# The gMLP stage in superblocks of 512 tokens, with u and the mixed values feature-major

## The diff under test

Stage 1 goes over 8 superblocks of 4 tiles. x is transposed in banks of 512 columns (4 tiles of one block of features) and evicted with 8 instructions of 128x512 a superblock, half on ScalarE and half on VectorE. v and the gate stay token-major; u is computed feature-major (w_in as the stationary operand), and so is the mix (vhat as the stationary operand), which makes yaT directly, without transposes of ya. The layernorm's gain and bias become per-partition scalars and one bias tile, its statistics come from bn_stats, and GpSimd multiplies by u where it added the bias before. The matmul groups of v, u, gate and projection rotate over four banks. The order on TensorE in a superblock is: v(i) with the projection of i-1, u(i) with the transposes of i+1, gate(i) with mix(i). The 32 casts are issued by GpSimd ahead of its products 0, 2, 4 and 6 of each superblock. The weights of stage 1 come in the order v, u, gate, projection, with a semaphore each, instead of one for all. In the diff below the removed lines, those of the functions shown above, are left out, as are small helpers.

```diff
...
+            biasT = sb(ph, "biasT", [128, 8, 128])
+            xts = [sb(ph, "xt%d" % i, [128, D]) for i in range(6)]
+            junk = sb(ph, "junk", [128, D], BF16)
+            hTs = [sb(ph, "hT%d" % i, [128, 8, 512], BF16) for i in range(2)]
+            vs = [sb(ph, "v%d" % i, [128, D]) for i in range(4)]
+            vhs = [sb(ph, "vh%d" % i, [128, D], BF16) for i in range(4)]
+            uT = sb(ph, "uT", [128, 8, 512])
+            gas = [sb(ph, "ga%d" % i, [128, D]) for i in range(4)]
+            tm = [sb(ph, "tm%d" % i, [128, 512]) for i in range(2)]
+            yaT = sb(ph, "yaT", [128, 8, 512], BF16)
             mas = [sb(ph, "mas%d" % i, [128, D]) for i in range(2)]
...
             def sp_x(t):
+                if t >= 6:
+                    sp.wait_ge(s_tpe, 8 * ((t - 6) // 4 + 1))
+                sp.dma_start(out=xts[t % 6][:], in_=x_d[rows(t), :]).then_inc(s_xt[t % 6], 16)
 
             def stage1_sp():
                 join([sp], end0)
+                for t in range(4):
+                    sp_x(t)
+                sp.dma_start(out=vs[0][:], in_=wsT_d.rearrange("p g q -> p (g q)")).then_inc(s_c1, 16)
+                for dst, src in ((vs[1], bs_d), (lng, lng_d), (lnb, lnb_d), (bga, bmg_d[:, 0:D])):
                     sp.dma_start(out=dst[:], in_=src).then_inc(s_c1, 16)
+                for i in range(NSB + 1):
+                    if i + 1 < NSB:
+                        for c in range(4):
+                            sp_x(4 * (i + 1) + c)
+                    if i >= 1:
+                        for c in range(4):
+                            t = 4 * (i - 1) + c
+                            sp.wait_ge(s_pd, 2 * t + 2)
+                            sp.dma_start(out=ma_d[rows(t), :], in_=mas[t % 2][:]).then_inc(s_mast[t % 2], 16)
+            def act_xsq(t):
+                act.wait_ge(s_xt[t % 6], 16 * (t // 6 + 1))
+                if t >= 8 and t % 4 == 0:
+                    act.wait_ge(s_xh, t - 4)
+                act.activation(out=junk[:], in_=xts[t % 6][:], func=AF.Square,
+                               accum_out=sx[t // 4 % 2][:, t % 4:t % 4 + 1])._wait_ge(s_xsq, t).then_inc(s_xsq, 1)
+            def act_v(i, j):
+                c, h = divmod(j, 2)
+                act.wait_ge(s_vpe, 8 * i + j + 1)
+                if i == 0 and j == 0:
+                    act.wait_ge(s_bias, 8)
+                if i >= 1 and h == 0:
+                    act.wait_ge(s_vh, 4 * (i - 1) + c + 1)
+                act.activation(out=vs[c][:, half(h)], in_=ps[mm_bank[("v", i, j)]][:],
+                               func=AF.Gelu_apprx_tanh).then_inc(s_va, 1)
+            def act_u(i, f):
+                act.wait_ge(s_upe, 8 * i + f + 1)
+                if i >= 1:
+                    act.wait_ge(s_my, 8 * (i - 1) + f + 1)
+                act.activation(out=uT[:, f, :], in_=ps[mm_bank[("u", i, f)]][:], func=AF.Gelu_apprx_tanh).then_inc(s_ua, 1)
+            def act_hT(i, k):
+                act.wait_ge(s_tpe, 8 * i + k + 1)
+                if i >= 2 and k == 0:
+                    act.wait_ge(s_gpe, 8 * (i - 1))
+                act.activation(out=hTs[i % 2][:, k, :], in_=ps[k % 2][:], func=AF.Identity, bias=B1[:, k, 0:1],
+                               scale=A1[:, k, 0:1]).then_inc(s_hTa, 1)
...
             def stage1_act():
                 join([act], end0)
+                for c in range(4):
+                    act_xsq(c)
+                for k in range(0, 8, 2):
+                    act_hT(0, k)
+                for i in range(NSB):
+                    for j in range(8):
+                        act_v(i, j)
+                        if j < 4 and i + 1 < NSB:
+                            act_xsq(4 * (i + 1) + j)
+                    for f in range(8):
+                        act_u(i, f)
+                        if f % 2 == 0 and i + 1 < NSB:
+                            act_hT(i + 1, f)
+                    for j in range(8):
+                        act_ga(i, j)
+            mm_bank, mm_free = {}, []
+            def pe_mm(kind, i, j, done, at):
+                n = len(mm_free)
+                if n >= 4:
+                    pe.wait_ge(*mm_free[n - 4])
+                mm_free.append((done, at))
+                mm_bank[(kind, i, j)] = 2 + n % 4
+                return ps[2 + n % 4]
+            def pe_T(i, k):
+                q = 8 * i + k
+                if k == 0:
+                    pe.wait_ge(s_xh, 4 * (i + 1))
+                if q >= 2:
+                    pe.wait_ge(s_hTd if k % 2 else s_hTa, q // 2)
+                for c in range(4):
+                    x = pe.transpose(ps[k % 2][:, c * 128:(c + 1) * 128], xts[(4 * i + c) % 6][:, k * 128:(k + 1) * 128],
+                                     ident_f[:])
+                x.then_inc(s_tpe, 1)
+            def pe_v(i, j):
+                c, h = divmod(j, 2)
+                o = pe_mm("v", i, j, s_va, 8 * i + j + 1)
+                if j == 0:
+                    pe.wait_ge(s_hTa, 4 * (i + 1))
+                    pe.wait_ge(s_hTd, 4 * (i + 1))
+                    if i == 0:
+                        pe.wait_ge(s_w1[0], 128)
+                pe_acc(o[:], [(hTs[i % 2][:, k, c * 128:(c + 1) * 128], w1[:, k, 1024 + h * 512:1536 + h * 512])
+                              for k in range(8)]).then_inc(s_vpe, 1)
+            def pe_u(i, f):
+                o = pe_mm("u", i, f, s_ua, 8 * i + f + 1)
+                if i == 0 and f == 0:
+                    pe.wait_ge(s_w1[1], 128)
+                pe_acc(o[:], [(w1[:, k, f * 128:(f + 1) * 128], hTs[i % 2][:, k, :]) for k in range(8)]).then_inc(s_upe, 1)
+            def pe_ga(i, j):
+                c, h = divmod(j, 2)
+                o = pe_mm("g", i, j, s_gd, 8 * i + j + 1)
+                if i == 0 and j == 0:
+                    pe.wait_ge(s_w1[2], 128)
+                pe_acc(o[:], [(hTs[i % 2][:, k, c * 128:(c + 1) * 128], w1[:, k, 2048 + h * 512:2560 + h * 512])
+                              for k in range(8)]).then_inc(s_gpe, 1)
+            def pe_mix(i, g):
+                q = 8 * i + g
                 if g == 0:
+                    pe.wait_ge(s_vh, 4 * (i + 1))
+                    if i == 0:
+                        pe.wait_ge(s_wpa, 16 * 9)
+                if q >= 2:
+                    pe.wait_ge(s_mt, q - 1)
+                for c in range(4):
+                    x = pe.matmul(ps[6 + g % 2][:, c * 128:(c + 1) * 128], vhs[c][:, g * 128:(g + 1) * 128], wsT[:, g, :],
+                                  start=True, stop=True)
+                x.then_inc(s_mpe, 1)
+            def pe_pa(i, j):
+                c, h = divmod(j, 2)
+                o = pe_mm("p", i, j, s_pd, 8 * i + j + 1)
+                if j == 0:
+                    pe.wait_ge(s_my, 8 * (i + 1))
+                pe_acc(o[:], [(yaT[:, k, c * 128:(c + 1) * 128], wpa[:, k, half(h)]) for k in range(8)]
+                       ).then_inc(s_ppe, 1)
 
             def stage1_pe():
                 join([pe], end0)
+                pe.wait_ge(s_c1, 80)
+                pe.wait_ge(s_one, 1)
+                for h in range(2):
+                    pe.matmul(ps[6 + h][:], tm[0][:, 0:128], vs[0][:, half(h)], start=True, stop=True).then_inc(s_rs, 1)
+                for k in range(8):
+                    pe_T(0, k)
+                for i in range(NSB + 1):
+                    for j in range(8):
+                        if i < NSB:
+                            pe_v(i, j)
+                        if i >= 1 and j >= 1:
+                            pe_pa(i - 1, j - 1)
+                    if i >= 1:
+                        pe_pa(i - 1, 7)
+                    if i < NSB:
+                        for f in range(8):
+                            pe_u(i, f)
+                            if i + 1 < NSB:
+                                pe_T(i + 1, f)
+                        for j in range(8):
+                            pe_ga(i, j)
+                            if i == 0 and j == 0:
+                                pe.wait_ge(s_bias, 8)
+                            pe_mix(i, j)
...
+            def dve_xhat(t):
+                if t % 4 == 0:
+                    dve.wait_ge(V.sem, V.n)
+                dve.tensor_scalar(out=xts[t % 6][:], in0=xts[t % 6][:], scalar1=sx[t // 4 % 2][:, 4 + t % 4:5 + t % 4],
+                                  scalar2=None, op0=ALU.mult).then_inc(s_xh, 1)
+            def dve_hT(i, k):
+                dve.wait_ge(s_tpe, 8 * i + k + 1)
+                if i >= 2 and k == 1:
+                    dve.wait_ge(s_gpe, 8 * (i - 1))
+                dve.tensor_scalar(out=hTs[i % 2][:, k, :], in0=ps[k % 2][:], scalar1=A1[:, k, 0:1], scalar2=B1[:, k, 0:1],
+                                  op0=ALU.mult, op1=ALU.add).then_inc(s_hTd, 1)
+            def dve_bn(i, c):
+                dve.wait_ge(s_va, 8 * i + 2 * c + 2)
+                for h in range(2):
+                    V.inc(dve.bn_stats(out=bst[:, c % 2, h, :], in_=vs[c][:, half(h)]))
```

(160 more changed lines are left out.)

173 lines of the change are left out of this document (30 added, 143 removed).

## The computation

```python
h = modulate(rmsnorm(x, norm1_g), sh1, sc1)
u_a, v_a, g_a = parts of h @ w_in                      # 1024 columns each
v = layernorm(gelu(v_a), ln_g, ln_b)
vc = v.reshape(B, L // 128, 128, 8, 128)               # chunks of 128 tokens, 8 groups
mixed = einsum('gpq,bnqgd->bnpgd', w_s, vc) + b_s
y_a = gelu(u_a) * mixed
ma = sigmoid(g_a + b) * (y_a @ w_proj_a)               # stored, read again by the merge
```

## Baseline

| | |
|---|---|
| time of the kernel, median of 3 (lowest to highest) | 4451.99 us (4371.46 to 4712.95) |
| the profiled execution: its time, span of the slowest core | 4390.44 us, 4389.1 us |
| span of the 8 cores | 4330.8 to 4389.1 us |
| mean granted TensorE clock of the core shown | 0.870 |
| busy over the whole span | PE 74%, PEld 37%, DVE 40%, ACT 31%, POOL 15% |
| stage 1, matmuls of the token tiles | from 209 us to 924 us |

### Its profile

How to read it: one execution, slowest core, us unless ns; L and a number is a source line. 1 busy time by engine, 2 the same in 40 slices (tenths; PEclk the granted TensorE clock), 3 DMA queues, 4 the chain that set the end, 5 groups by cost and what they waited for, 6 DMA issues and landing times.

```text
span 4389.1 us, 57249 instructions; the slowest of 8 cores (4330.8 to 4389.1 us)
## 1 busy us (share of the span) xinstructions
PE 3249.9 (74%) x17501; PEld 1613.7 (37%) x17785; DVE 1753.5 (40%) x4861; ACT 1357.5 (31%) x2787; POOL 637.8 (15%) x662
## 2 busy tenths in 40 slices
PE   4677777734766666776766676279999999999990
PEld 4333333311333333333333333234444444444440
DVE  0155555522445545445445443423232232322225
ACT  0044444413444444444444442111111111111113
POOL 1011111110111111111111110022111211121010
PEclk9888888865788888888888887589999999999995
DMA  9689999995433343333333341538878887887749
GB/s 198 195 120 141 140 137 140 137 171 99 74 82 87 91 98 91 85 83 82 83 87 85 83 102 45 194 100 217 249 233 227 230 259 211 225 250 231 208 89 311
DMA packets 198119, 655.07 MB, mean 149 GB/s; under 512 B 18848, under 2 KB 20672, under 8 KB 189504
## 3 DMA queue, kind: packets, MB, share of 16 engines
q1 hardware_dynamic: 106768, 449.78, 31.8%
q0 software_dynamic: 90144, 201.35, 31.4%
q10 hardware_dynamic: 912, 0.28, 0.0%
HBM read 708.76 MB, written 227.28 MB: 213 GB/s over the span
## 4 chain that ended last, share of the span: by engine, by line
PE 61%; DVE 14%; DMA 9%; issue 8%; ACT 4%; POOL 1%; DVEq 1%; SPq 0%; ACTq 0%; another core or an unknown queue 0%; POOLq 0%
PE ps L125 54%; DMA s_xt<-x 4%; PE ps L785 3%; DMA s_wblk<-w_ada 2%; ACT s_hT L345 2%; DVE s_qrot L1128 1%; DVE s_rt L1123 1%; DMA s_xin<-acc_s 1%; DVE s_h2f L1190 1%; PE ps L800 1%; DMA s_xt<-w_out 1%; PE ps L1698 1%; DVE s_rt L1129 1%; DVE s_h2f L1193 1%; DVE s_qrot L1132 1%
## 5 line engine op out<-in xcount | busy, mean ns | idle before, releaser
L125 PE MATMUL ps<-s_w,s_hT 128*128 128x512 bf16 x2725 | 746.0, 426 | 286.6 <-ACT s_hT L345 149.3
L125 PEld LDWEIGHTS ps<-s_w,s_hT 128*128 128x128 bf16 x2832 | 292.4, 108 | 664.7 <-issue 435.8
L125 PE MATMUL ps<-s_xeT,s_wg 128*128 128x512 bf16 x2008 | 482.6, 380 | 9.2 <-issue 7.2
L125 PE MATMUL ps<-s_xeT,s_wu 128*128 128x512 bf16 x2007 | 482.5, 380 | 8.9 <-issue 6.8
L125 PE MATMUL ps<-s_wd,s_hTm 128*128 128x512 bf16 x1997 | 450.4, 379 | 21.2 <-DVE s_hTm L1778 18.5
L1778 DVE TENSOR_TENSOR s_hTm<-ps,s_sg 128x512 bf16<-128x512 f32 x256 | 177.1, 692 | 660.8 <-PE ps L125 533.2
L1001 ACT ACTIVATE s_PT<-ps 128x512 bf16<-128x512 f32 x632 | 349.0, 599 | 284.9 <-PE ps L785 284.8
L1750 ACT ACTIVATE s_sg<-ps 128x512 f32<-128x512 f32 x256 | 152.1, 597 | 911.9 <-PE ps L125 869.7
L125 PEld LDWEIGHTS ps<-s_xeT,s_wu 128*128 128x128 bf16 x2048 | 200.4, 98 | 252.5 <-issue 12.8
L125 PEld LDWEIGHTS ps<-s_xeT,s_wg 128*128 128x128 bf16 x2048 | 200.9, 98 | 249.0 <-issue 9.2
L125 PEld LDWEIGHTS ps<-s_wd,s_hTm 128*128 128x128 bf16 x2048 | 196.6, 98 | 249.8 <-issue 26.0
(11 more groups left out here) (215 smaller groups left out, 4297.1 us busy)
## 6 DMA issues: line engine op xcount, KB each, us to landing
s_stg<-w_exp_gate SPq DMA_DIRECT2D x128, 1024.0 KB, 9.5
wu_s<-w_exp_up POOLq DMA_DIRECT2D x32, 2048.0 KB, 24.1
wd_s<-w_exp_down POOLq DMA_DIRECT2D x32, 2048.0 KB, 24.0
s_wu<-wu_s SPq DMA_DIRECT2D x32, 2048.0 KB, 12.1
s_wd<-wd_s SPq DMA_DIRECT2D x32, 2048.0 KB
s_xt<-x SPq DMA_DIRECT2D x64, 512.0 KB, 10.5
s_wblk<-w_ada SPq DMA_DIRECT2D x12, 2048.0 KB, 10.5
ma_s<-s_mas SPq DMA_DIRECT2D x32, 512.0 KB, 11.7
```

The costliest lines, as they stand in the source:

```text
L125: inst = pe.matmul(out, l, r, start=(i == 0), stop=(i == n - 1))
```

## On the chip

Slower: a run takes 0.67% more time than it did.

The changed kernel took 4403.17 us (median of 5 runs, 4397.21 to 4413.43); the kernel before took 4371.46, 4374.44 and 4381.17 us. In some executions of any kernel here the cores of one die run at a lower clock and the time is some per cent longer, as in two more of the kernel before (4451.99 and 4712.95 us), and the ratios leave these out. The ratio is 1.0067, 95% interval [1.0042, 1.0092]. So the kernel is 0.7% slower, where a gain of 60 us was forecast, and the time lies just above the range of 4240 to 4400 us.

What follows compares the result with a forecast made beforehand. The prediction took stage 1's DMA queue as the bound, at 20 to 21 us a tile: draining 30 to 90 us earlier, 60 off the profiled 4389 gave 4325 us, range 4240 to 4400; 4240 if the queue isn't the limit.

Steps and rivals of the forecast that it cites:

- a gain of 60 us: Whole kernel: the queue drains some 30 to 90 us earlier, so 60 us off the profiled 4389 us, 4325.
- the DMA floor: Stage 1: DMA engines moving 3 MB a tile, casts plus x and ma, allow no less than 20 to 21 us.
- What the change does to the arithmetic: Stage 1: TensorE alone would allow 16.6 us a tile, 5.6 less; 180 us less some 30 leaves 150.
- The way from the queue to stage 2: Stage 1's end: stage 2's weights queue behind the casts; stage 2 starts at 1016 us, last projection ends at 924.
- The late start of the casts: Stage 1's first superblock: it starts its casts late, about 40 us.
- the way to slower: Stage 1: four casts in one burst hold GpSimd's issue; a superblock takes 100 us, not 89: 4480 us; slower 0.08.

## Afterwards

### Why the prediction was wrong: the DMA floor was taken too low

**The main cause.** Stage 1 carries 32 casts of expert weights, which have nothing to do with its arithmetic. A cast takes 18.6 us of the DMA engines and x and ma of four tiles 16 us, so the stage needs 32 x 18.6 + 8 x 16 = 723 us of them, 22.6 us a tile. Three traces bear it out: from the issue of the first cast to the landing of the 32nd, less the time in which no cast was outstanding, passed 730 us in the kernel before, 708 in the changed one and 725 with its casts issued earlier. The kernel before computed a tile in 22.2 us. The change made the arithmetic 218 us shorter, and none of it could be kept, as the engines had no room. With the casts moved to the next stage, where the engines were 37% busy, the changed kernel took 4184.5 us, against 4377.2 at the lowest for the kernel before (both the lowest times, without an interval); with half of them moved its ratio to the kernel before was 0.958 [0.954, 0.962]; the kernel before gained nothing from moving them (1.002 [1.001, 1.004]).

**What the change does to the arithmetic: right, and sized too low.** The prediction took 16.6 us a tile for TensorE and 150 us for the stage. With the casts away a tile took 61.2 / 4 = 15.3 us, and the stage ended at 715 us instead of 933. The missing part is the clock. The busy time of the kernel before, 17.4 us a tile, was spent at a granted clock of 0.88 of 2.4 GHz on average; once TensorE had no pauses between tiles it was granted 1.00 from 300 to 700 us (97 to 99% busy). The matmuls of 512 columns with w_in took 424 ns on average before and 379 then; 1256 of them in 27 tiles make 2.1 us a tile, more than the 1.3 that were missing. A sum of busy times at the old clock was too long for a stage that loses its pauses.

**The floor of the DMA engines: the step that failed.** The prediction named this limit, read the right rows for it (share 0.99, landings of 33.4 us at a spacing of 22) and then put the floor at 20 to 21 us a tile, by taking some latency off the 18.8 us of a cast in an idle stage and adding 3 us for x and ma. It is 22.6: no latency came off, as casts queue back to back, and x and ma cost 4 (3 where no cast ran beside them, by a DMA share of 0.20 in the 61.2 us of four tiles). Those 2 us a tile are the 60 us that were forecast. Its sum doesn't hold as it stands either. 32 tiles at 20 to 21 us are 640 to 672 us; the queue of the kernel before took 740 us, from 201 to 941; less 40 us for the late start that leaves a gain of 28 to 60 us, not of 30 to 90, and the 60 that were taken were its upper end. With 22.6 us the same sum gives 23 us of loss. The trace of before held the answer in another form: landings that grow along the stage, 23.1, 34.7, 46.0 us, at 22.2 us between issues. From the 17th to the 29th cast, with no wait at an issue between them, they grow by 11.3 us, 0.9 us each, so, as an estimate, a cast with its tile's x and ma needed 22.2 + 0.9 = 23 us. A queue that grows is over its capacity; the median of the landings hides that.

The Trainium skill, in "DMA: Bandwidth & Descriptors" (Bandwidth), puts each core's share of HBM at about 358 GB/s when both cores of a pair stream. By that, as an estimate, a cast that reads 4.2 MB and writes 2.1 MB takes 17.6 us; the trace agrees roughly, with 6.3 MB in 18.6 us, 338 GB/s. No run here tells HBM from the DMA engines as the limit.

**The way from the queue to stage 2: misread.** The prediction had stage 2's weights wait behind the casts, and read in this way the 92 us that pass in the kernel before from the last projection to stage 2. With the casts moved out of that kernel, stage 2 started at 1017 us as before, so these 92 us are the last store of ma and stage 2's own loads. In the changed kernel the weights were issued at 972.8 us, when the last store of ma had landed, with one cast outstanding for 5 us more, and they landed as fast as with no casts in the stage (medians of the three groups 20.9, 39.6 and 54.1 us against 20.9, 40.6 and 54.8). The full queue reached stage 2 by GpSimd's wait, which held up the arithmetic, as told below. The weights stood behind casts only where the product with gelu(u) was on VectorE.

**The late start of the casts: right in kind, too small.** It was priced at 40 us. The queue was empty for 67 us in the first superblock (the first cast landed at 224.6 us, the second was issued at 291), as casts sit ahead of products that come only after v and u. It was empty for another 14 us when the first burst after GpSimd's wait was through. The last cast landed at 978 us instead of 941 in the kernel before. With four more casts issued at the start it landed at 917 us, but stage 2 started only 11 us sooner, as GpSimd's waits still held up the arithmetic. With both the early issue and the product off GpSimd, the DMA engines were busy without a gap (share 1.00 from 200 to 950 us), and the ratio was 0.995 [0.993, 0.997].

**GpSimd held at its issue: named only as the way to slower, and of another form.** It was priced as four casts in a burst that slow each superblock to 100 us. The bursts did no such thing: the superblocks without a wait took 64 to 67 us, and those with two casts in place of four 64 to 66. Instead the 16th and the 31st cast each wait until every earlier one has landed, 106.6 and 82.0 us, and with them the products that the projection needs, so that TensorE stood for 189 us. By itself this isn't the cause of the lost gain: with the product moved to VectorE the arithmetic ended at 765 us and stage 2 still started at 1057, since GpSimd then waited 230 us, until 30 casts had landed, before it could issue stage 2's weights. It is the form in which the full queue reached the arithmetic. Issuing earlier alone left those waits at 188.6 us and the ratio at 1.002 [0.999, 1.005].

What stays open: with casts in the stage, half or all, a superblock took 65 us, without them 61.2, at a granted clock of 0.98 and 1.00. In 400 us TensorE waited 18 us with half of the casts in the stage and 5.6 without any, mostly for the normed x and for bank space behind VectorE's product with the gate. VectorE had itself waited 32.5 us for stores of ma, which took 12.2 us in place of 2.6. The stage also started later with a cast issued ahead of it: its first transposes came at 228 us on the mean of the 8 cores, and at 210 without casts, as its constants took longer to land. No run took these apart.

### What to carry to other kernels

Before an already dense stage is made faster, add up what its DMA engines carry, at prices measured in that stage, and compare it with the stage's length: transfers for later stages that were free become the limit. Look whether time to landing grows from issue to issue, as that shows a queue over its capacity, while an engine still waits little for it. If it does, move the traffic to where the engines are idle together with the change; and keep arithmetic that others wait for off the engine that issues bulk DMAs.

### What the hardware showed that was not expected

- GpSimd's issue of a cast stopped after 15 casts until the queue was empty: at the 16th and 31st cast, in the kernel before for 7.8 and 19.2 us, in the changed one for 106.6 and 82.0 us, with the product on VectorE for 143.3 and 229.9 us. With 16 casts in the stage there was none: the 15th had landed 41 us after its issue at 693 us, before the 16th was due at 742. Why it is 15 casts, no run shows. The wait is as long as what is outstanding, so a backlog is paid at once and at a place that the code doesn't show.
- x and ma on SyncE's queue suffered from full DMA engines, but not from the length of GpSimd's queue. Without casts x landed in 4.7 us and ma in 2.6 (medians). In the kernel before, where casts took 31 to 35 us, they took 15.8 and 11.7 us; in the changed one (304 to 490 us), where casts took 94 to 102 us, they took 15.1 and 10.8. The Trainium skill, in "DMA: Bandwidth & Descriptors" (Queues, rings and completion order), says that each engine takes turns between its queues, packet by packet; by that rule a short transfer doesn't wait for a long queue's end, and the trace agrees, with these numbers.
